# The opening of a transformer-trunk kernel: x tile 0 on another DMA queue, and the first keys, the later x tiles and the value products placed anew

## The chip, the cores and the metric

The kernel runs on all 8 cores of one Trainium2 chip. There is one launch; core c works on batch c // 4 and on a quarter of its 8192 tokens. The metric is the device time of the slowest core in microseconds (us); smaller is better. Time before: 959.02 us, the median of 3 runs (958.67 to 960.21).

## The reference

One layer of an encoder trunk, D = 1024, two batches of 8192 tokens:

```
h = RMSNorm(x) * norm_mix;  P = h @ w_in -> q_A k_A v_A q_B k_B v_B gate_A gate_B
A = 2-D neighbourhood attention (8 heads of 64, q and k RMS-normalised per head)
B = sliding-window attention (8 query heads, 2 key/value heads, q and k normalised)
x = x + (sigmoid(gate_A) * (A @ w_branch_a) + sigmoid(gate_B) * (B @ w_branch_b)) @ w_out
x = x + (silu(h2 @ w_gate) * (h2 @ w_up)) @ w_down,   h2 = RMSNorm(x) * norm_ffn
```

The change touches only the first two lines of it: the norm of x, and the products of the keys and values.

## The kernel before

A core owns 16 tiles of 128 tokens and needs two tiles of neighbours on either side: NE = 20 "x tiles", numbered e = 0 to 19. The program of each engine is written out by hand, engine by engine, with semaphores between them. The stages are: the front (x tiles, keys and values), the queries, attention A with the gate products beside it, attention B, the branch and output products, and the feed-forward part, which is the longest.

In the front each x tile passes through these helpers:

- the load: `load_x` (L1093, POOL's DMA queue, tiles 0 to 6) or `x_load` (L1268, SP's queue, tiles 7 to 19). The weights come through POOL's queue as well (`load_w`, L1089); they are float32 in memory and are cast to bf16 on the way. `WvA` comes in two halves.
- `x_square` (L904, ACT): sum of squares of the tile, into the buffer `hb`
- `x_rstd` (L1097 and L1100, POOL): two tiny operations that turn the sum into 1 / rms
- `h_scale` (L678, DVE): `hb` = x * 1/rms * norm weights (`gvec`), bf16
- `x_turn` (L332, PE): 8 transposes of `hb` into PSUM bank 4, of which there is one; so it waits for the `h_copy` of the tile before it
- `h_copy` (L684, DVE): bank 4 to `hT`, the transposed h
- `v_group` (L341 with WvA, PE): the values; `v_copy` (L912, ACT) and `v_store` (L1274, SP) take them to memory
- `k_group` (L341 with WkA and, for tiles 1 to 18, WkvB, PE): the keys of both attentions. `square` (L922), `reduce` (L694), `invert` (L701), `root` (L935), `normalize` (L717), `turn` (L373, PE) and `turned` (L942) then normalise and transpose them.

`gvec` is made by two small products (L582) that spread the row of norm weights over 128 partitions, and one copy (L824).

The order: a lead-in brings tiles 0 to 4 through `v_group`; then follow 20 "steps", e = 0 to 19, and step e ends with `k_group(e)`. The table `FRONT` (L301) says what else step e has: `FRONT[e] = e + 5` for e < 10, and 11: 15, 13: 16, 15: 17, 17: 18, 19: 19. In step e PE does `x_turn(FRONT[e] + 1)`, `v_group(FRONT[e])`, `turn(e - 2)`, `k_group(e)`; DVE does `h_scale(FRONT[e] + 2)`, `h_copy(FRONT[e] + 1)`, `normalize(e - 1)`, `reduce(e)`, `invert(e)`; ACT does `v_copy(FRONT[e])`, `turned(e - 2)`, `square(e)`, `x_square(FRONT[e] + 4)`, `root(e)`. A step that is not in the table has neither `x_turn` nor `v_group`; it is called short below, the others full. `x_load(e)` waits for `h_scale(e - 5)`. When the steps are over, PE goes straight on to the queries.

Of the kernel before, what the change touches and what calls it, by code (L numbers as in the profile page):

```python
# [5 lines left out]
F32 = mybir.dt.float32  # L6
# [10 lines left out]
NE = 20  # L17
# [66 lines left out]
def build_program():  # L84
# [137 lines left out]
    def sem(name):  # L222
        return nc.alloc_semaphore(name)

    s_setp, s_ident, s_ones = sem("setp"), sem("ident"), sem("ones")
    s_xld = [sem("xld%d" % i) for i in range(8)]
    s_gv, s_cst, s_gbc = sem("gv"), sem("cst"), sem("gbc")
    s_w = {k: sem("w_" + k) for k in w_grp}
    s_vA2 = sem("w_vA2")
# [68 lines left out]


    LEAD = 5  # L300
    FRONT = {e: e + LEAD for e in range(10)}  # L301
    FRONT.update({11: 15, 13: 16, 15: 17, 17: 18, 19: 19})

    def gate_bank(g):
        return 2 + g if g < 2 else 6 + g % 2
# [17 lines left out]
    def pe_program():  # L323
# [185 lines left out]
        def branch(u, c):  # L509
            k = 8 * u + c  # L510
            if c == 0:
                PE.wait_ge(s_oB, 4 * u + 4)
            if u == 0:
                PE.wait_ge(s_xwy[c], 32 if c < NXP else 16)
            if k < 2:
                PE.wait_ge(s_expB, 47)
            else:
                PE.wait_ge(s_t1, k - 1)
            for p in range(4):
                ins = PE.matmul(bank(k % 2), lhsT=WY[c][:, p, :], rhs=QAT[:, 4 * u:4 * u + 4, p, :],  # L520
                                start=(p == 0), stop=(p == 3))
            ins.then_inc(s_ya, 1)
            if k < 2:
                PE.wait_ge(s_expB, 48)
            else:
                PE.wait_ge(s_t2, k - 1)
# [52 lines left out]
        PE.wait_ge(s_scale, 1)  # L579
        PE.wait_ge(s_gv, 16)  # L580
        for half in range(2):
            ins = PE.matmul(bank(half), lhsT=onesrow[:], rhs=grow[:, half * 512:(half + 1) * 512],  # L582
                            start=True, stop=True)
        ins.then_inc(s_gbc, 1)
        x_turn(0)
        v_group(0)
        x_turn(1)
# [4 lines left out]
            if e == 1:  # L592
                x_turn(2)
        for e in range(NE):
            if e in FRONT:
                if FRONT[e] + 1 < NE:
                    x_turn(FRONT[e] + 1)
                v_group(FRONT[e])
            if e >= 2:
                turn(e - 2)  # L600
            k_group(e)
# [71 lines left out]
    def dve_program():  # L673
# [146 lines left out]
        DVE.memset(onesrow[:], 1.0).then_inc(s_scale, 1)  # L820
        DVE.wait_ge(s_setp, 2)
        DVE.tensor_copy(out=ident[:], in_=identf[:]).then_inc(s_ident, 1)
        DVE.wait_ge(s_gbc, 1)
        DVE.tensor_copy(out=gvec[:], in_=bank(0, 2)).then_inc(s_scale, 1)  # L824
        h_scale(0)
        for e in range(LEAD + 1):
            h_copy(e)
            h_scale(e + 1)
        for e in range(NE):
            if e in FRONT:  # L830
                if FRONT[e] + 2 < NE:
                    h_scale(FRONT[e] + 2)
                if FRONT[e] + 1 < NE:
                    h_copy(FRONT[e] + 1)
            if e >= 1:
                normalize(e - 1)
            reduce(e)
            invert(e)
            if e == 0:
                DVE.wait_ge(s_cst, 16)  # L840
                DVE.scalar_tensor_tensor(out=qsA[:], in0=cst[:, 0:1], scalar=8.0, in1=cst[:, 1:2],
                                         op0=ALU.mult, op1=ALU.mult)
# [52 lines left out]

    def act_program():
        def x_square(e):
            if e < NXP:
                ACT.wait_ge(s_xwy[e], 16)
            else:  # L900
                ACT.wait_ge(s_xld[e % 8], 16 * ((e - NXP) // 8 + 1))
            if e >= 4:
                ACT.wait_ge(s_xtr, e - 3)
            ACT.activation(out=hb[e % 4][:], in_=xt[e % 8][:], func=AF.Square,  # L904
                           accum_out=ssqx[:, e:e + 1]).then_inc(s_stat, 1)
# [112 lines left out]
        def silu(u, j):  # L1018
# [3 lines left out]
                ACT.wait_ge(s_u, k - 1)  # L1022
            ACT.activation(out=sgb[s][:], in_=bank(2 * s), func=AF.Silu).then_inc(s_silu, 1)  # L1023

        for e in range(4):
            x_square(e)
        for e in range(LEAD):
            v_copy(e)
            x_square(e + 4)
        for e in range(NE):  # L1030
            if e in FRONT:
                v_copy(FRONT[e])
            if e >= 2:
                turned(e - 2)
            square(e)
            if e in FRONT and FRONT[e] + 4 < NE:
                x_square(FRONT[e] + 4)
            root(e)
        for tt in range(NT):
            square(NE + tt)  # L1040
# [44 lines left out]
    def pool_program():  # L1085
# [70 lines left out]
                               op=ALU.pow).then_inc(s_rs2, 1)  # L1156


        load_x(0)
        load_w("vA", 0, 2)  # L1160
        load_x(1)
        load_w("vA", 1, 2)
# [21 lines left out]
        for e in range(LEAD):  # L1184
            if e in VONES:
                v_ones(e)
            x_rstd(e + 4)
        for e in range(NE):
            if e in FRONT:
                if FRONT[e] + 4 < NE:  # L1190
                    x_rstd(FRONT[e] + 4)
                if FRONT[e] in VONES:
                    v_ones(FRONT[e])
            if 2 <= e < 10 and e % 2 == 0:
                POOL.wait_ge(s_red, e + 1)
                load_w("qA" if e < 6 else "qB", (e // 2 - 1) % 2, 2)
            if e == 12:
                POOL.wait_ge(s_red, e + 1)
                POOL.dma_start(out=tabAsb[:], in_=tabA).then_inc(s_tabA, 16)
                POOL.dma_start(out=tabBsb[:].rearrange("p a b -> p (a b)"), in_=tabB).then_inc(s_tabB, 16)  # L1200
# [64 lines left out]
    def sp_program():  # L1265
# [55 lines left out]
            SP.dma_start(out=x2t[tile % 2][:], in_=out[tile * 128:(tile + 1) * 128, :]).then_inc(s_x2l[tile % 2], 16)  # L1321

        SP.dma_start(out=grow[:], in_=gmix).then_inc(s_gv, 16)
        SP.dma_start(out=cst[:], in_=consts).then_inc(s_cst, 16)
        x_load(7)
        for e in range(LEAD):
            v_store(e)
            x_load(e + 8)
        for e in range(NE):
            if e in FRONT:  # L1330
                v_store(FRONT[e])
                if FRONT[e] + 8 < NE:
                    x_load(FRONT[e] + 8)

        SP.wait_ge(s_proj, NE)
        for i in range(NV):
# [125 lines left out]
```

## Time and profile before

| | |
|---|---|
| median of 3 runs | 959.02 us |
| the profiled execution, its own time | 956.07 us |
| its span, from first to last instruction, slowest core (core 0) | 955.0 us |
| spans of cores 0 to 7 | 955.0, 954.2, 953.8, 952.1, 952.1, 953.7, 952.6, 953.3 us |
| PE busy on core 0 | 932.9 us (98%) |
| DVE, ACT, POOL busy | 395.4, 336.1, 214.8 us |

The page is of core 0; a row names the core where it is another. A busy PE row gives the start, the duration of the group of matmuls and, in brackets, how long PE had been idle before it and what released it. Matmuls overlap by a little: eight products of 128x512 last 1.89 us, and the next group starts 1.73 us after their start.

### The profile page before, as it was taken

Reading aid. Unit: us, or ns where it says so; the run is one execution under the profiler, and the core shown is the slowest. Engines: PE = TensorE matmul, PEld = TensorE weight load, DVE = VectorE, ACT = ScalarE, POOL = GpSimd, SP = SyncE. Lnnn points to the kernel's source line nnn. Section 1 sums busy time; section 2 is a strip of 40 time slices with the busy share of each in tenths; the row PEclk is TensorE's granted clock in tenths of the full one; section 3 lists DMA queues with packets and bytes.
Section 4 is the critical chain, followed back from the end, with each engine's and each line's share of the span. In section 5 each row is a group of like instructions: output and inputs, shape, how many; then the busy total and the mean of one; then the engine's idle time right before and its main releaser. Section 6 shows DMA issues by size and latency. Waiting matters only on the chain.

```text
span 955.0 us, 16529 instructions; the slowest of 8 cores (952.1 to 955.0 us)
## 1 busy us (share of the span) xinstructions
PE 932.9 (98%) x5686; PEld 446.5 (47%) x5686; DVE 395.4 (41%) x622; ACT 336.1 (35%) x561; POOL 214.8 (22%) x290
## 2 busy tenths in 40 slices
PE   4899999999999999999999999999999999999998
PEld 2466644444554444444444444444444444444443
DVE  3476657666555555787843221111111221122111
ACT  3366566377877876023233210011101111011100
POOL 4242048833222322755411400000000000000000
PEclk9899999999999999999999999999999999999999
DMA  8976664488637962799877972200022000310012
GB/s 197 230 179 124 111 127 88 80 159 185 151 80 140 216 144 70 180 247 304 229 164 155 172 116 88 88 1 1 1 98 79 1 1 20 113 45 0 1 45 88
DMA packets 62978, 107.78 MB, mean 113 GB/s; under 512 B 21937, under 2 KB 37809, under 8 KB 62514
## 3 DMA queue, kind: packets, MB, share of 16 engines
q1 hardware_dynamic: 50514, 69.89, 24.3%
q0 software_dynamic: 12384, 36.84, 23.8%
q8 instruction: 48, 0.79, 0.4%
q14 instruction: 32, 0.26, 0.1%
HBM read 107.84 MB, written 27.83 MB: 142 GB/s over the span
## 4 chain that ended last, share of the span: by engine, by line
PE 96%; DMA 2%; DVE 1%; issue 1%; POOL 0%; ACT 0%; DVEq 0%; ACTq 0%; POOLq 0%; SPq 0%
PE ps L574 32%; PE ps L668 16%; PE ps L341 15%; PE ps L464 12%; PE ps L544 6%; PE ps L520 3%; PE ps L528 3%; PE ps L416 2%; PE ps L481 2%; PE ps L440 2%; DMA WvA<-w_va 1%; PE ps L497 1%; PE ps L332 1%; PE ps L556 1%; PE ps L373 1%
## 5 line engine op out<-in xcount | busy, mean ns | idle before, releaser
L574 PE MATMUL ps<-hT,WGU 128*128 128x512 bf16 x1408 | 306.0, 379 | 0.0
L574 PEld LDWEIGHTS ps<-hT,WGU 128*128 128x128 bf16 x1408 | 137.3, 98 | 165.5
L1023 ACT ACTIVATE sgb<-ps 128x512 f32<-128x512 f32 x88 | 52.5, 597 | 359.9 <-PE ps L574 359.9
L818 DVE TENSOR_TENSOR uT<-ps,sgb 128x512 bf16<-128x512 f32 x88 | 60.9, 692 | 247.8 <-ACT sgb L1023 247.8
L668 PE MATMUL ps<-WD,uT 128*128 128x512 bf16 x704 | 152.6, 379 | 0.0
L464 PE MATMUL ps<-hT,wgr 128*128 128x512 bf16 x512 | 133.1, 382 | 0.6 <-DVE qq L717 0.6
L668 PEld LDWEIGHTS ps<-WD,uT 128*128 128x128 bf16 x704 | 68.7, 98 | 83.2
L892 DVE TENSOR_TENSOR x2t<-ps,x2t 128x1024 f32<-128x1024 f32 x16 | 19.6, 1225 | 132.1 <-PE ps L668 132.1
L1131 POOL TENSOR_SCALAR sg<-th 128x512 bf16<-128x512 f32 x64 | 41.3, 649 | 133.7 <-ACT th L972 86.4
L464 PEld LDWEIGHTS ps<-hT,wgr 128*128 128x128 bf16 x512 | 39.5, 97 | 52.0 <-issue 19.5
L956 ACT ACTIVATE PR<-ps 128x768 bf16<-128x768 f32 (+2 forms) x80 | 54.2, 684 | 17.4 <-PE ps L416 14.7
L544 PE MATMUL ps<-Wout,yT 128*128 128x512 bf16 x256 | 60.3, 379 | 0.0
L740 DVE TENSOR_TENSOR PT<-PR,tabAsb 128x256 bf16<-128x256 bf16 (+2 forms) x96 | 42.2, 454 | 30.1 <-ACT PR L956 27.5
L979 ACT ACTIVATE PRb<-ps 128x1024 bf16<-128x1024 f32 x48 | 49.2, 1026 | 15.2 <-PE ps L481 12.1
L694 DVE TENSOR_REDUCE ssq<-sq 128x10 f32<-128x650 f32 (+2 forms) x36 | 36.1, 1003 | 42.5 <-ACT sq L922 42.5
L1147 POOL TENSOR_TENSOR yT<-t1s,t2s 128x512 bf16<-128x512 f32 x32 | 41.4, 1296 | 35.6 <-DVE t2s L794 29.3
L1117 POOL TENSOR_TENSOR rstd<-ssq,mhalf 128x16 f32<-128x16 f32 x16 | 46.4, 2902 | 10.2 <-DVE ssq L694 10.2
L763 DVE TENSOR_TENSOR PTb<-PRb,tabBsb 128x1024 bf16<-128x1024 bf16 x48 | 33.4, 695 | 35.7 <-ACT PRb L979 35.3
L995 ACT ACTIVATE h2b<-xt 128x1024 bf16<-128x1024 f32 x16 | 16.9, 1057 | 82.9 <-DVE xt L802 82.9
L922 ACT ACTIVATE sq<-ps 128x640 f32<-128x640 f32 (+2 forms) x36 | 30.3, 841 | 44.0 <-PE ps L341 44.0
L972 ACT ACTIVATE th<-ps 128x512 f32<-128x512 f32 x64 | 38.2, 597 | 6.3 <-PE ps L464 5.7
L544 PEld LDWEIGHTS ps<-Wout,yT 128*128 128x128 bf16 x256 | 25.0, 98 | 30.0
(107 smaller groups left out, 959.4 us busy)
## 6 DMA issues: line engine op xcount, KB each, us to landing
xt<-xe SPq DMA_DIRECT2D x29, 512.0 KB, 7.3
WGU<-w_gu POOLq DMA_DIRECT2D x22, 512.0 KB, 8.6
gts<-sg SPq DMA_DIRECT2D x64, 128.0 KB, 3.6
gl<-gts SPq DMA_DIRECT2D x32, 256.0 KB, 7.7
out<-xt SPq DMA_DIRECT2D x16, 512.0 KB, 8.3
x2t<-out SPq DMA_DIRECT2D x16, 512.0 KB, 3.4
out<-x2t SPq DMA_DIRECT2D x16, 512.0 KB, 2.6
WD<-w_dn POOLq DMA_DIRECT2D x22, 256.0 KB, 20.2
```

The costliest lines, as they stand in the source:

```text
L341: ins = PE.matmul(pb, lhsT=src[:, c, c0:c0 + 128], rhs=Wsb[group][:, c, :], start=(c == 0), stop=(c == 7))
L464: ins = PE.matmul(bank(gate_bank(g)), lhsT=wgr[q % 4][:, c, :], rhs=hT[:, c, u * 512:(u + 1) * 512], start=(c == 0), stop=(c == 7))
L544: ins = PE.matmul(bank(6 + x % 2), lhsT=yT[u % 2][:, k, i * 128:(i + 1) * 128], rhs=Wout[:, k, half * 512:(half + 1) * 512], start=(k == 0 ...
L574: ins = PE.matmul(bank(2 * s + half), lhsT=WGU[j][:, half, c, :], rhs=hT[:, c, u * 512:(u + 1) * 512], start=(c == 0), stop=(c == 7))
L668: ins = PE.matmul(bank(d0 + c), lhsT=uT[j][:, i * 128:(i + 1) * 128], rhs=WD[j][:, c * 512:(c + 1) * 512], start=(j == 0), stop=(j == NFC ...
L740: ins = DVE.tensor_tensor(out=PT[n % 6][:, :, 64 + c0:64 + c0 + w], in0=pv[:, :, s0:s0 + w], in1=tv[:, :, t0:t0 + w], op=ALU.mult)
L818: DVE.tensor_tensor(out=uT[j][:], in0=bank(2 * s + 1), in1=sgb[s][:], op=ALU.mult).then_inc(s_u, 1)
L956: ACT.activation(out=PR[n % 3][:, 0:4 * nq].rearrange("p (b x) -> p b x", b=2), in_=bank(2 * (n % 2), 2).rearrange("p (b x) -> p b x", b=2 ...
L979: ACT.activation(out=PRb[n % 2][:], in_=bank(b0, 2), func=AF.Exp).then_inc(s_expB, 1)
L1023: ACT.activation(out=sgb[s][:], in_=bank(2 * s), func=AF.Silu).then_inc(s_silu, 1)
L1117: POOL.tensor_tensor(out=rstd[s][:], in0=ssq[s][:], in1=mhalf[:], op=ALU.pow).then_inc(s_rstdq, 1)
L1147: POOL.tensor_tensor(out=yT[(k // 8) % 2][:, k % 8, :], in0=t1s[k % 2][:], in1=t2s[k % 2][:], op=ALU.add).then_inc(s_yadd, 1)
```

## The change

1. x tile 0 is loaded by SP, right behind the row of norm weights and ahead of the small table of constants, with a semaphore of its own; POOL's queue begins with the first half of WvA.
2. ACT runs a one-element Square (into the new tile `early`) before it waits for x tile 0, so the table load stands ahead of that wait.
3. Each half of the spread norm weights signals for itself, and `gvec` is copied in two halves.
4. `FRONT` goes. Four tables say what is placed in which step: values (`V_AT`), `x_turn` and `h_copy` (`XTURN_AT`), `h_scale` (`XSCALE_AT`), `x_square` and `x_rstd` (`XSQ_AT`). The lead-in no longer does `h_scale(6)` and the squares of tiles 6 to 8. Step 0 has no value product and no `x_turn`, step 1 only `v_group(5)`, step 2 only `x_turn(6)`; steps 3 to 12 have `x_turn(e + 4)` and `v_group(e + 3)`; tiles 17, 18, 19 are turned in steps 14, 16, 18.

```diff
+    V_AT = {1: 5}
+    V_AT.update({e: e + 3 for e in range(3, 13)})
+    V_AT.update({14: 16, 16: 17, 18: 18, 19: 19})
+    XTURN_AT = {e: e + 4 for e in range(2, 13)}
+    XTURN_AT.update({14: 17, 16: 18, 18: 19})
+    XSCALE_AT = {e: e + 5 for e in range(1, 12)}
+    XSCALE_AT.update({13: 17, 15: 18, 17: 19})
+    XSQ_AT = {e: e + 6 for e in range(14)}
-    FRONT = {e: e + LEAD for e in range(10)}
-    FRONT.update({11: 15, 13: 16, 15: 17, 17: 18, 19: 19})
...
 # PE
-            if e in FRONT:
-                if FRONT[e] + 1 < NE:
-                    x_turn(FRONT[e] + 1)
-                v_group(FRONT[e])
+            if e in XTURN_AT:
+                x_turn(XTURN_AT[e])
+            if e in V_AT:
+                v_group(V_AT[e])
...
 # DVE
-        DVE.wait_ge(s_gbc, 1)
-        DVE.tensor_copy(out=gvec[:], in_=bank(0, 2)).then_inc(s_scale, 1)
+        for half in range(2):
+            DVE.wait_ge(s_gbc, half + 1)
+            ins = DVE.tensor_copy(out=gvec[:, half * 512:(half + 1) * 512], in_=bank(half))
+        ins.then_inc(s_scale, 1)
...
-                if FRONT[e] + 2 < NE:
-                    h_scale(FRONT[e] + 2)
-                if FRONT[e] + 1 < NE:
-                    h_copy(FRONT[e] + 1)
+            if e in XSCALE_AT:
+                h_scale(XSCALE_AT[e])
+            if e in XTURN_AT:
+                h_copy(XTURN_AT[e])
...
 # ACT
+        ACT.wait_ge(s_scale, 1)
+        ACT.activation(out=early[:], in_=onesrow[0:1, 0:1], func=AF.Square)
...
-            if e in FRONT and FRONT[e] + 4 < NE:
-                x_square(FRONT[e] + 4)
+            if e in XSQ_AT:
+                x_square(XSQ_AT[e])
...
 # POOL and SP
-        load_x(0)
+        SP.dma_start(out=xt[0][:], in_=xe[0:128, :]).then_inc(s_x0, 16)
```

How the order moves. First PE at the end of the lead-in; `hb2` and `hb3` hold x tiles 6 and 7 here, a product with WvA is a `v_group`, one with WkA or WkvB belongs to a `k_group`. Before:

```order
L341 MATMUL ps<-WvA_65,hT_45 128x512 x8
L332 MATMUL ps<-ident_52,hb2_81 128x128 x8
L341 MATMUL ps<-WvA_65,hT_45 128x512 x8
L341 MATMUL ps<-WkA_66,hTh_78 128x512 x8
L332 MATMUL ps<-ident_52,hb3_82 128x128 x8
L341 MATMUL ps<-WvA_65,hT_45 128x512 x8
L341 MATMUL ps<-WkA_66,hTh_78 128x512 x8
L341 MATMUL ps<-WkvB_67,hTh_78 128x256 x8
```

And now:

```order
L349 MATMUL ps<-WvA_66,hT_45 128x512 x8
L349 MATMUL ps<-WkA_67,hTh_79 128x512 x8
L349 MATMUL ps<-WvA_66,hT_45 128x512 x8
L349 MATMUL ps<-WkA_67,hTh_79 128x512 x8
L349 MATMUL ps<-WkvB_68,hTh_79 128x256 x8
L340 MATMUL ps<-ident_52,hb2_82 128x128 x8
L381 MATMUL ps<-ident_52,qn0_93 128x128 x4
L349 MATMUL ps<-WkA_67,hT_45 128x512 x8
```

The keys of tiles 0 and 1 and the values of tile 5 now stand ahead of the turn of tile 6.

Second ACT in step 4 and DVE at the seam of steps 4 and 5 (`xt2` holds tile 10, `xt4` tile 12 and `xt5` tile 13 at this place). ACT, before, squares tile 13:

```order
L922 ACTIVATE sq0_90<-ps 128x10x64
L926 ACTIVATE VB_47<-ps 128x2x64
L904 ACTIVATE hb1_80,ssqx_57<-xt5_73 128x1024
```

and DVE, before, goes on with the scaling of tile 12:

```order
L701 RECIPROCAL ssq1_100<-ssq1_100 128x10
L678 SCALAR_TENSOR_TENSOR hb0_79<-xt4_72,rsx_58,gvec_51 128x1024
L684 COPY hT_45<-ps 128x8x128
L717 TENSOR_TENSOR qn1_93<-ps,rstd1_103 128x640
```

ACT now squares tile 10:

```order
L933 ACTIVATE sq0_91<-ps 128x10x64
L937 ACTIVATE VB_47<-ps 128x2x64
L915 ACTIVATE hb2_82,ssqx_58<-xt2_71 128x1024
```

and DVE now goes on with the scaling of that same tile 10:

```order
L708 RECIPROCAL ssq1_101<-ssq1_101 128x10
L685 SCALAR_TENSOR_TENSOR hb2_82<-xt2_71,rsx_59,gvec_51 128x1024
L691 COPY hT_45<-ps 128x8x128
L724 TENSOR_TENSOR qn1_94<-ps,rstd1_104 128x640
```

A tile's scaling now comes one step after its square, where it came two steps after. Third PE in steps 13 and 14 of the change (`hb1` holds tile 17): step 13 is short, and the turn of tile 17 stands right behind it.

```order
L381 MATMUL ps<-ident_52,qn2_95 128x128 x5
L349 MATMUL ps<-WkA_67,hT_45 128x512 x8
L349 MATMUL ps<-WkvB_68,hT_45 128x256 x8
L340 MATMUL ps<-ident_52,hb1_81 128x128 x8
L349 MATMUL ps<-WvA_66,hT_45 128x512 x8
```

DVE at the same place, where tile 17 is in `xt1`:

```order
L708 RECIPROCAL ssq0_100<-ssq0_100 128x10
L685 SCALAR_TENSOR_TENSOR hb1_81<-xt1_70,rsx_59,gvec_51 128x1024
L724 TENSOR_TENSOR qn0_93<-ps,rstd0_103 128x640
L701 TENSOR_REDUCE ssq1_101<-sq1_92 128x10
L708 RECIPROCAL ssq1_101<-ssq1_101 128x10
```

The scaling of tile 17 stands in the short step 13, behind the reciprocal of step 12. Before, it stood in the full step 11, and the turn of tile 17 two steps later, in 13.

## Rows read from the trace of the kernel before

**Rows 1.** The page: busy time, share of the span and instructions of each engine.

```profile
PE 932.9 (98%) x5686; PEld 446.5 (47%) x5686; DVE 395.4 (41%) x622; ACT 336.1 (35%) x561; POOL 214.8 (22%) x290
```

**Rows 2.** Spans and granted clock by core.

```profile
core 0: 955.0 us, clock 0.996
...
core 2: 953.8 us, clock 0.997
```

**Rows 3.** Timeline, core 0, PE: start, duration, line, operation [idle before].

```profile
31.45 1.89 PE L341 MATMUL ps<-WvA,hT 128*128 128x512 bf16 x8
36.49 1.01 PE L332 MATMUL ps<-ident,hb 128*128 128x128 bf16 x8 [3.15 <-DVE hb L678]
...
46.64 0.56 PE L332 MATMUL ps<-ident,hb 128*128 128x128 bf16 x7
```

**Rows 4.** The same on core 2.

```profile
33.57 1.89 PE L341 MATMUL ps<-WvA,hT 128*128 128x512 bf16 x8
36.36 0.61 PE L332 MATMUL ps<-ident,hb 128*128 128x128 bf16 x8 [0.90 <-DVE hb L678]
...
45.03 0.61 PE L332 MATMUL ps<-ident,hb 128*128 128x128 bf16 x8
```

**Rows 5.** Timeline, core 0, the opening.

```profile
6.80 1.28 ACT L904 ACT_TABLE_LOAD   x1 [6.80 <-DMA xt<-xe]
...
16.41 1.87 PE L341 MATMUL ps<-WvA,hTh 128*128 128x512 bf16 x4 [0.55 <-DMA WvA<-w_va]
```

**Rows 6.** DMA of 0 to 5 us: busy tenths in 40 slices of 0.125 us.

```profile
DMA  0000000000000001000042102735999929976000
```

**Rows 7.** By tile, WvA, WkA and WkvB: time of their issue, and to landing.

```profile
L1089 POOL DMA_DIRECT2D WvA<-w_va x2: 553/560/567, 2.2 to 3.3; - x2
...
DMA to landing us min/median/max: 8.5/10.7/13.0
...
L1089 POOL DMA_DIRECT2D WkA<-w_ka x1: 607/607/607, 14.7 to 14.7; - x1
...
DMA to landing us min/median/max: 14.4/14.4/14.4
...
L1089 POOL DMA_DIRECT2D WkvB<-w_kvb x1: 548/548/548, 15.8 to 15.8; - x1
...
DMA to landing us min/median/max: 22.3/22.3/22.3
```

**Rows 8.** Timeline, core 0, one full step, all engines.

```profile
60.87 1.04 PE L341 MATMUL ps<-WkvB,hT 128*128 128x256 bf16 x8
...
63.76 0.20 ACT L904 ACTIVATION_READ_ACCUMULATOR hb<-xt 128x1 f32 x1
...
64.00 1.25 DVE L678 SCALAR_TENSOR_TENSOR hb<-xt,rsx,gvec 128x1024 bf16<-128x1024 f32 x1
...
65.17 0.68 DVE L684 COPY hT<-ps 128x1024 bf16<-128x1024 bf16 x1
...
66.80 0.61 PE L332 MATMUL ps<-ident,hb 128*128 128x128 bf16 x8
```

**Rows 9.** Timeline, core 0: from a sum of squares to the scaling that waits for it.

```profile
33.62 0.19 ACT L904 ACTIVATION_READ_ACCUMULATOR hb<-xt 128x1 f32 x1
...
34.95 1.28 DVE L678 SCALAR_TENSOR_TENSOR hb<-xt,rsx,gvec 128x1024 bf16<-128x1024 f32 x1 [2.54 <-POOL rsx L1100]
```

**Rows 10.** Timeline, core 0, PE around the short step 10.

```profile
86.13 1.04 PE L341 MATMUL ps<-WkvB,hT 128*128 128x256 bf16 x8
...
89.93 0.61 PE L332 MATMUL ps<-ident,hb 128*128 128x128 bf16 x8
...
94.11 1.04 PE L341 MATMUL ps<-WkvB,hT 128*128 128x256 bf16 x8
95.21 0.44 PE L373 MATMUL ps<-ident,qn 128*128 128x128 bf16 x5
```

**Rows 11.** Windows of 1 us, core 0: span, PE busy (x), granted clock, DMA share, GB/s.

```profile
37.00:38.00 1.00, 1.00 (x7) 0.50 0.92 261
```

More of the change, by code:

```diff
@@ L130, in build_program @@
     qsB = at("qsB", [128, 1], F32, SM + 32)
+    early = at("early", [1, 1], F32, SM + 64)
     sinkexp = at("sinkexp", [128, 8], F32, SM + 96)
@@ L226, in build_program @@
     s_xld = [sem("xld%d" % i) for i in range(8)]
+    s_x0 = sem("x0")
     s_gv, s_cst, s_gbc = sem("gv"), sem("cst"), sem("gbc")
@@ L513, in branch @@
             if u == 0:
-                PE.wait_ge(s_xwy[c], 32 if c < NXP else 16)
+                PE.wait_ge(s_xwy[c], 32 if 0 < c < NXP else 16)
             if k < 2:
@@ L581, in pe_program @@
         for half in range(2):
-            ins = PE.matmul(bank(half), lhsT=onesrow[:], rhs=grow[:, half * 512:(half + 1) * 512],
-                            start=True, stop=True)
-        ins.then_inc(s_gbc, 1)
+            PE.matmul(bank(half), lhsT=onesrow[:], rhs=grow[:, half * 512:(half + 1) * 512],
+                      start=True, stop=True).then_inc(s_gbc, 1)
         x_turn(0)
@@ L827, in dve_program @@
             h_copy(e)
-            h_scale(e + 1)
+            if e < LEAD:
+                h_scale(e + 1)
         for e in range(NE):
-            if e in FRONT:
-                if FRONT[e] + 2 < NE:
-                    h_scale(FRONT[e] + 2)
-                if FRONT[e] + 1 < NE:
-                    h_copy(FRONT[e] + 1)
+            if e in XSCALE_AT:
+                h_scale(XSCALE_AT[e])
+            if e in XTURN_AT:
+                h_copy(XTURN_AT[e])
             if e >= 1:
@@ L897, in x_square @@
         def x_square(e):
-            if e < NXP:
+            if e == 0:
+                ACT.wait_ge(s_x0, 16)
+            elif e < NXP:
                 ACT.wait_ge(s_xwy[e], 16)
@@ L1028, in act_program @@
             v_copy(e)
-            x_square(e + 4)
+            if e + 4 <= LEAD:
+                x_square(e + 4)
         for e in range(NE):
-            if e in FRONT:
-                v_copy(FRONT[e])
+            if e in V_AT:
+                v_copy(V_AT[e])
             if e >= 2:
@@ L1186, in pool_program @@
                 v_ones(e)
-            x_rstd(e + 4)
+            if e + 4 <= LEAD:
+                x_rstd(e + 4)
         for e in range(NE):
[L1189 to L1193, printed above, removed]
+            if e in XSQ_AT:
+                x_rstd(XSQ_AT[e])
+            if e in V_AT and V_AT[e] in VONES:
+                v_ones(V_AT[e])
             if 2 <= e < 10 and e % 2 == 0:
@@ L1329, in sp_program @@
         for e in range(NE):
[L1330 to L1333, printed above, removed]
+            if e in V_AT:
+                v_store(V_AT[e])
+                if V_AT[e] + 8 < NE:
+                    x_load(V_AT[e] + 8)
         SP.wait_ge(s_proj, NE)
```

## The prediction

> **What bounds the kernel now.** I read the page first: PE is busy for 932.9 us of the span of 955.0 [rows 1], so a change of order can give back only the 22 us in which PE stands still, and can add to them. The timeline of PE then shows where most of them lie: ahead of 47 us. From the turn of x tile 8 on, PE goes through the front with hardly a wait, and on into the queries. So I work out when each core reaches the same amount of work, and carry the difference to the end unchanged. The reader should look at two cores, since the slowest one counts [rows 2].
>
> Core 0: the values of tile 4 start at 31.45 and let the next group start at 33.18 (1.73 us later). Then PE waits 3.15 us for tile 6, whose load is late, and tile 8 is turned at 46.64 [rows 3]. In between lie 13.46 us. What PE does there costs 8.67 us where nothing disturbs it: core 2, from 36.36 to 45.03 [rows 4]. So core 0 **loses 4.8 us** here, of which some 1.5 are clock: from the turn of tile 6 to that of tile 8 it needs 10.15 us instead of 8.67, with the granted clock at 0.50, the lower level, after that wait [rows 3, 11]. Core 2 gets there later: 33.57 plus 1.73 is 35.30, and from there to 45.03 it loses only **1.05 us** [rows 4].
>
> In front of that stands the DMA. x tile 0 lands at about 6.8 us and then ACT loads a table for 1.28 us; yet the second half of the first value product waits until 16.41 for WvA [rows 5], issued at 3.3 and landed 13.0 later [rows 7].
>
> **The change part by part.**
>
> *x tile 0 on SP, the early table load, norm weights in halves.* The table load takes 1.28 us out of tile 0's path, and the half copy hides one half of the copy behind the second product. This brings the scaling of tile 0 forward by 2 to 3 us, and I cost it at nothing: the cover is WvA, which ends last at 16.41 [rows 5]. If WvA came much earlier, tile 0 would count. What counts is how much earlier WvA's second half lands; call it s. At best s is the whole transfer of tile 0, which leaves POOL's queue: between the two halves' landings (10.7 and 16.3 [rows 7]) lie 5.55 us for one x tile and one half that is read as float32, twice the bytes; a third is 1.85 us. At worst it is nothing, if the DMA engines only trade one load for another. There is a head start: SP's short transfers move at 2.5 us (slices 20 to 22), POOL's queue starts at 3.0 (slice 24) [rows 6]; that is 0.5 to 0.6. I take **s = 1.2**, halfway between head start and best case. All that follows in the lead-in hangs on WvA and moves by s, and the landings of WkA (29.1) and WkvB (38.1) [rows 7] too, since they stand in the same queue.
>
> The Trainium skill weighs against the best case: by the page "DMA: Bandwidth & Descriptors", section "Queues, rings and completion order", each DMA engine takes turns between the queues that have work. By it tile 0 would take its time from WvA from another queue as well, s would be the head start, and the sum below 0.6 us dearer.
>
> *Keys 0 and 1 and values 5 ahead of the turn of tile 6.* With V the end of the lead-in's issue (33.18 on core 0), PE goes on: WkA landed at 29.1, so keys 0 at V, values 5 at V + 1.73, keys 1 at V + 3.46 and their WkvB part at V + 5.19 = 38.37, where WkvB has just landed (38.1). Nothing waits, and the whole loss above goes: **-4.8** on core 0, **-1.05** on core 2.
>
> *The new waits.* Squares, scaling and copies of a tile now depend on the step just before. Four of them:
>
> First, turn 6. ACT squares tile 6 only after the square of keys 0. In a full step the accumulator is read 2.05 us after the end of the keys (61.91 to 63.96 [rows 8]), without the copy of VB some 1.8. From there to the scaling it takes 1.14 (33.81 to 34.95 [rows 9]), the scaling 1.28, and 0.25 until PE starts. Keys 0 end at V + 1.89, so PE can turn tile 6 at V + 6.36, and is free at V + 6.06: **+0.3**.
>
> Second, turn 7, in step 3. It waits for the copy of tile 6, which on DVE stands behind the scaling of tile 7, and that behind the square of keys 1 on ACT. With T the end of a key group: accumulator T + 2.05, scaling from T + 3.2, the copy starts 1.17 behind the scaling's start and lasts 0.68 [rows 8], plus 0.25: T + 5.3. Here T is V + 6.2, so V + 11.5. PE has only turn 6, turn 0 and keys 2 (0.45 + 0.23 + 2.6) and is free at V + 9.7: **+1.8**.
>
> Third, turns 8 to 16 in the full steps. The same chain gives T + 5.3, while a full step brings PE to its next turn at T + 4.9 (61.91 to 66.80 [rows 8]). Before, the square was made a step earlier, and the scaling started at T + 2.1. The gap is 0.4. A step that was held up gives the next one 0.4 of slack, so it comes every other step. Turn 8 has slack from the short step 2; turns 9, 11, 13, 15 wait: **+1.6**. From below it is nothing; from above 0.4 in each of 8 steps, 3.2. I take the half by this argument.
>
> Fourth, turns 17, 18 and 19. Their scalings stand in the short steps 13, 15, 17, behind the reciprocal of a full step, and end at T + 3.3 (65.25 [rows 8]); with 0.25, T + 3.6. A short step brings PE to the turn at T + 2.8 (87.17 to 89.93 [rows 10]). **+2.5** for three. Zero is possible only if DVE were ahead here, and it is not: its reduction waits for ACT's square in every step.
>
> Given back: before, the turn at the head of step 12 waited until 95.21 instead of 94.99 [rows 10], and step 16 has the like; DVE has no scaling in the steps ahead of the short ones now: **-0.45**.
>
> New waits together: 0.3 + 1.8 + 1.6 + 2.5 - 0.45 = **5.75 us** on every core.
>
> *Nothing for:* loads of tiles 8 to 19 (issued steps ahead; SP's loads of tiles 11 and 12 go out some us later, behind scalings 6 and 7, and are squared in steps 5 and 6), value stores, the rest of the program, whose order is the same.
>
> **The sum.** Core 0: 955.0 - 4.8 + 5.75 - 1.2 = 954.75. Core 2: 953.8 - 1.05 + 5.75 - 1.2 = 957.3, the slowest now. Before, a core that came late out of the lead-in caught up, as the others waited for tile 6; now lateness goes through to the end. So the slowest core goes from 955.0 to 957.3, +2.3. That stands against the profiled execution (956.07); its span and the median of the runs, 959.02, differ by 4 us for reasons that the change does not touch. **959.0 + 2.3 = 961.3 us.** A measurement of this kernel tells about 0.2% (1.9 us) from no change, so this is only just beyond it.
>
> **The rivals.**
>
> *Faster: DVE keeps ahead of PE.* If ACT, POOL and DVE pass tiles on faster than the rows say, so that waits three and four do not show, 5.75 becomes 1.65 and core 2 ends at 953.2, -1.8; core 0 at 950.7. With s at its best, 956.6 us. For it: the gap of wait three is only 0.4. Against: wait four follows from one row and PE's own step. The point from which it decides is a scaling that starts at T + 2.8 in full steps and ends by T + 2.5 in short ones. 957.2 us, chance 0.2.
>
> *The clock falls at turn 7.* On core 0 a wait of 3.15 us was followed by the lower clock [rows 3, 11], at a price of 1.5. The new wait of 1.8 us is shorter; core 2's 0.90 was followed by full speed [rows 4]. 962.8 us, chance 0.2.
>
> *The change does not bring WvA earlier.* The queues share the DMA engines, which are full; s is 0 to 0.6. 961.9 to 962.5 us, chance 0.15. The rule of the Trainium skill on taking turns (same page and section) speaks for this one.
>
> *Tile 0's time leaves the queue wholly.* s = 1.85: 960.7 us, chance 0.1.
>
> The forecast itself has 0.35. The range takes in s and the half of wait three on either side and the faster rival's centre: 957.0 to 963.4. Faster by over 0.2% (below 957.1) is part of the first rival and errors of my own: 0.18. Within 0.2% (957.1 to 960.9) are the rest of that rival, the best s, and the lower part of my case: 0.30. Slower: 0.52.
>
> **What would show it.** In the profile after: ACT's first table load before 3 us and WvA's second half landing 0.6 to 1.9 us earlier; no wait between values 4 and keys 1; a wait of PE of 1.5 to 2 us ahead of the turn of tile 7, on DVE's copy; waits of about 0.4 us at every other turn up to tile 16, and about 0.8 at those of tiles 17, 18, 19, on DVE's scaling. I am wrong if PE turns tiles 9 to 16 without a wait, if the three late waits are missing, or if the slowest core is one that was fast before for a reason beyond 130 us.

## The result, and the profile after

The changed kernel took **961.2 us** (median of 20 runs, 959.0 to 964.0), the kernel before beside it 959.0 (20 runs): ratio **1.0025**, 95% interval 1.0017 to 1.0032. It is slower by about 2.3 us (0.25%); the interval excludes no change, though only just. The forecast was 961.3. One term behind it was wrong all the same, and other things had to make up for it; that is what the experiments are about.

In the page of the profile after, the slowest core is now core 4: busy time of PE, to be held against [rows 1].

```profile
span 959.9 us, 16533 instructions; the slowest of 8 cores (955.0 to 959.9 us)
...
PE 934.5 (97%) x5686; PEld 446.8 (47%) x5686; DVE 396.6 (41%) x623; ACT 337.1 (35%) x562; POOL 205.5 (21%) x289
```

PE does the same matmuls and stands still for 25 us instead of 22. The spans by core, against [rows 2]:

```profile
core 0: 957.2 us, clock 0.997
...
core 2: 957.5 us, clock 0.999
...
core 4: 959.9 us, clock 0.998
```

The forecast had 954.75 for core 0, which is 2.5 less than measured, and 957.3 for core 2, which is 0.2 less. Core 4 is special in this execution: by the waits of its PE it also lost 2.5 us after the front (1.3 for DVE's `xt`, 1.2 for `h2b`), behind a late load around 425 us. In the 20 runs core 2 is the slowest most often (6 times), core 4 five times.

Now the opening of core 0 after (all engines; start, duration, engine, line, operation, [idle before]), against [rows 5]:

```profile
1.39 1.28 ACT L1037 ACT_TABLE_LOAD   x1 [1.39 <-DVE onesrow L827]
1.47 0.38 SPq L1337 DMA_DIRECT2D xt<-xe  x1
1.55 0.66 POOL L1103 DMA_DIRECT2D WvA<-w_va  x1 [0.87 <-POOLq L85]
...
6.11 1.06 ACT L915 ACTIVATE hb<-xt 128x1024 bf16<-128x1024 f32 x1 [3.22 <-DMA xt<-xe]
...
8.51 1.28 DVE L685 SCALAR_TENSOR_TENSOR hb<-xt,rsx,gvec 128x1024 bf16<-128x1024 f32 x1 [1.28 <-POOL rsx L1114]
```

The change does what it says: the table is loaded at 1.39, and tile 0 is scaled at 8.51, two microseconds sooner than before (10.50). These are the rows of before, core 0, for that scaling, for the first half of the first value product and for the second value product:

```profile
10.50 1.28 DVE L678 SCALAR_TENSOR_TENSOR hb<-xt,rsx,gvec 128x1024 bf16<-128x1024 f32 x1 [2.72 <-POOL rsx L1100]
...
13.99 1.87 PE L341 MATMUL ps<-WvA,hTh 128*128 128x512 bf16 x4 [1.05 <-DVE hTh L684]
...
20.07 1.89 PE L341 MATMUL ps<-WvA,hTh 128*128 128x512 bf16 x8 [0.94 <-DVE hTh L684]
```

And this is PE of the same core now, from the first value product to the turn of tile 7, against [rows 3, 5]:

```profile
12.00 1.87 PE L349 MATMUL ps<-WvA,hTh 128*128 128x512 bf16 x4 [1.05 <-DVE hTh L691]
16.00 1.87 PE L349 MATMUL ps<-WvA,hTh 128*128 128x512 bf16 x4 [2.13 <-DMA WvA<-w_va]
17.66 1.06 PE L340 MATMUL ps<-ident,hb 128*128 128x128 bf16 x8
19.66 3.54 PE L349 MATMUL ps<-WvA,hTh 128*128 128x512 bf16 x8 [0.94 <-DVE hTh L691]
...
33.03 1.89 PE L349 MATMUL ps<-WvA,hT 128*128 128x512 bf16 x8
34.76 1.89 PE L349 MATMUL ps<-WkA,hTh 128*128 128x512 bf16 x8
...
39.94 1.04 PE L349 MATMUL ps<-WkvB,hTh 128*128 128x256 bf16 x8
41.50 0.61 PE L340 MATMUL ps<-ident,hb 128*128 128x128 bf16 x8 [0.52 <-DVE hb L685]
...
46.17 0.61 PE L340 MATMUL ps<-ident,hb 128*128 128x128 bf16 x8 [1.20 <-DVE hT L691]
```

The first half of the first value product starts two microseconds sooner than before (12.00 for 13.99), the second only when WvA has landed: 16.00 for 16.41. The gain in front has become idle time, 2.13 us for 0.55. And the next value product lasts 3.54 us where before it had 1.89. That is the pace of the lower clock level, and PE has it from its start in both kernels: each half of the first value product, four products, takes 1.87 us, before and after. What differs is how long it stays. The granted clock in the windows of 20 to 23 us reads 1.00, but the trace's record of it begins only at 23.03 us on this core (at 19.07 before), just where the pace doubles; so for this stretch the level is read from the durations. The lead-in ends later (34.76) than before (33.18), not sooner. From 33.03 on, the waits stand where the forecast has them: none between values 4 and keys 1, a short one at the turn of tile 6, 1.20 at that of tile 7, which is less than was forecast.

The tile WvA on core 0, issue and landing, against [rows 7]:

```profile
L1103 POOL DMA_DIRECT2D WvA<-w_va x2: 550/607/664, 1.6 to 2.7; - x2
...
DMA to landing us min/median/max: 8.6/10.8/13.1
```

The second half is issued at 2.7 instead of 3.3 and lands 13.1 later: 15.8, for 16.3 before. On the mean of the 8 cores the landing is 15.85 after and 15.76 before: nothing gained.

Last, PE of core 0 further on, against [rows 8, 10]:

```profile
56.64 0.61 PE L340 MATMUL ps<-ident,hb 128*128 128x128 bf16 x8 [0.20 <-DVE hT L691]
...
67.11 0.61 PE L340 MATMUL ps<-ident,hb 128*128 128x128 bf16 x8 [0.20 <-DVE hT L691]
...
77.58 0.61 PE L340 MATMUL ps<-ident,hb 128*128 128x128 bf16 x8 [0.21 <-DVE hT L691]
...
88.05 0.61 PE L340 MATMUL ps<-ident,hb 128*128 128x128 bf16 x8 [0.20 <-DVE hT L691]
...
101.92 0.61 PE L340 MATMUL ps<-ident,hb 128*128 128x128 bf16 x8 [0.72 <-DVE hb L685]
...
110.73 0.61 PE L340 MATMUL ps<-ident,hb 128*128 128x128 bf16 x8 [0.72 <-DVE hb L685]
...
119.55 0.61 PE L340 MATMUL ps<-ident,hb 128*128 128x128 bf16 x8 [0.72 <-DVE hb L685]
```

These are the turns of tiles 9, 11, 13, 15 and of 17, 18, 19. A turn that does not wait starts 0.87 us after the WkvB group of the step before (60.82 to 61.69). The one at 56.64 comes 1.24 after it (55.40), so the wait costs 0.37 and not the 0.20 in the bracket, since a matmul's end overlaps the next; the one at 101.92 comes 1.76 after it (100.16): 0.89. The reader should measure such waits from start to start.

The chain behind the 56.64, core 0, step 4 of the change:

```profile
50.35 1.04 PE L349 MATMUL ps<-WkvB,hT 128*128 128x256 bf16 x8
...
52.29 1.06 ACT L915 ACTIVATE hb<-xt 128x1024 bf16<-128x1024 f32 x1
...
53.24 0.20 ACT L915 ACTIVATION_READ_ACCUMULATOR hb<-xt 128x1 f32 x1
...
54.61 1.28 DVE L685 SCALAR_TENSOR_TENSOR hb<-xt,rsx,gvec 128x1024 bf16<-128x1024 f32 x1 [1.05 <-POOL rsx L1114]
...
55.81 0.68 DVE L691 COPY hT<-ps 128x1024 bf16<-128x1024 bf16 x1
```

With T = 51.39, the end of the keys, the accumulator ends at T + 2.05, the scaling starts at T + 3.2, and PE turns at T + 5.25: the three numbers of the forecast (2.05, 3.2, 5.3).

### The profile page after: what moved, and what is told of

Same layout as the page of the kernel before. It is cut to its first block, busy times and chain, and to the rows that moved or that the text cites. A ratio compares the mean times of both kernels' runs of the same rounds, so it can differ in the third digit from the quotient of the medians.

```text
span 959.9 us, 16533 instructions; the slowest of 8 cores (955.0 to 959.9 us)
## 1 busy us (share of the span) xinstructions
PE 934.5 (97%) x5686; PEld 446.8 (47%) x5686; DVE 396.6 (41%) x623; ACT 337.1 (35%) x562; POOL 205.5 (21%) x289
## 4 chain that ended last, share of the span: by engine, by line
PE 88%; DMA 5%; DVE 2%; issue 2%; ACT 1%; POOL 1%; DVEq 0%; ACTq 0%; POOLq 0%; SPq 0%
PE ps L582 32%; PE ps L675 16%; PE ps L472 13%; PE ps L349 12%; PE ps L552 4%; PE ps L424 2%; PE ps L528 2%; PE ps L536 2%; PE ps L448 2%; PE ps L489 2%; DMA xt<-xe 2%; DMA out<-xt 2%; DMA WvA<-w_va 1%; PE ps L505 1%; PE ps L340 1%
## 5 line engine op out<-in xcount | busy, mean ns | idle before, releaser
L1145 POOL TENSOR_SCALAR sg<-th 128x512 bf16<-128x512 f32 x64 | 41.2, 646 | 132.8 <-ACT th L983 89.5
```

Source lines behind the costliest of these rows:

```text
L1145: POOL.tensor_scalar(out=sg[g % 3][:], in0=th[g % 3][:], scalar1=0.5, scalar2=0.5, op0=ALU.mult, op1=ALU.add).then_inc(s_sig, 1)
```

## The experiments

Two theories about the loss. **Placement:** the squares that come only one step ahead of their scaling, and the scalings in short steps, cost PE 5.7 us of new waits and give back less than that. **Opening:** the loss, or a part of it, comes from the opening. In the table the ratio is to the kernel before, measured on the same chip. Then come mean values over the 8 cores of the profiled execution: when WvA's second half has landed, V (end of the lead-in), and the start Q of the first query product. WvA, V and Q are of one execution each. The last column is the mean of the 8 cores' spans over the timed executions that the ratio rests on, less that of the kernel before, with its standard error.

| run | ratio (95%) | WvA | V | Q | cores' mean, us |
|---|---|---|---|---|---|
| before | 1 | 15.76 | 33.67 | 124.58 | |
| after | 1.0025 (1.0017 to 1.0032) | 15.85 | 34.04 | 128.05 | |
| e1_start_only | 0.9995 (0.9986 to 1.0005) | 15.44 | 33.40 | 124.60 | -0.3 ± 0.15 |
| e2_place_only | 1.0023 (1.0013 to 1.0033) | 15.74 | 33.25 | 127.74 | +2.5 ± 0.15 |
| e3_square_early | 1.0011 (1.0002 to 1.0020) | 15.45 | 33.33 | 124.56 | +0.5 ± 0.18 |
| e4_late_scale | 1.0013 (1.0004 to 1.0022) | 15.47 | 33.99 | 126.81 | +1.9 ± 0.13 |
| e5_both | 0.9974 (0.9963 to 0.9984) | 15.47 | 34.16 | 123.70 | -2.4 ± 0.19 |
| e6_keys0_first | 0.9974 (0.9964 to 0.9985) | 15.76 | 33.28 | 122.73 | -2.1 ± 0.13 |
| e7_both_old_start | 0.9964 (0.9951 to 0.9977) | 15.62 | 32.76 | 121.81 | -3.1 ± 0.16 |
| e12_repaired_again | 0.9972 (0.9961 to 0.9984) | 15.80 | 32.82 | 121.77 | -2.7 ± 0.16 |
| e10_fill | 0.9967 (0.9955 to 0.9978) | 15.65 | 33.05 | 122.79 | -3.0 ± 0.25 |
| e8_before_again | one execution | 15.64 | 33.08 | 124.70 | |
| e9_no_x0_load | one execution | 13.98 | 32.74 | 121.36 | |

**Opening alone, placement alone.** The first is the kernel before with parts 1 to 3 of the change, the second the kernel after without them:

```diff
+        ACT.wait_ge(s_scale, 1)
+        ACT.activation(out=early[:], in_=onesrow[0:1, 0:1], func=AF.Square)
...
-        load_x(0)
...
+        SP.dma_start(out=xt[0][:], in_=xe[0:128, :]).then_inc(s_x0, 16)
```

> The kernel before with the opening of the change alone (x tile 0 on SP, early table load, norm weights in halves), order table as before. My theory now: the DMA engines are full, so the second half of WvA lands as before (15.3 to 16.3 us), the first value product only waits longer between its halves (2 us instead of 0.5), and the start of the first query product stays at 124.6 us in the mean of the cores (before) within 0.5; ratio to before 1.000 within 0.001. Forecast's theory (s = 1.2): WvA lands about 1 us earlier and the time falls by 0 to 1.2 us (0.1%). A third: the longer wait leaves the clock low, the second value product takes 3.5 us on most cores, and the time rises by up to 1.5 us.

> The placement tables of the change with the opening of before. If the placement is the cause: the same waits as in the change (turn 7 about 1.4 us, four of 0.36, three of 0.88), first query product at 127.5 to 128.5 us in the mean, ratio to before 1.0025 to 1.0035. If the opening has a part in the loss, it is less than the 1.0025 of the change.

Measured: the opening alone changes nothing that can be told (0.9995, interval across 1), the placement alone loses what the change loses (1.0023 against 1.0025). So the placement is the cause. The trace of the placement alone has the waits of the change as well: on core 1 a bracket of 1.54 us at the turn of tile 7, 0.20 at four turns of full steps, and 1.10, 0.72 and 0.72 at those of tiles 17, 18 and 19; why the first of these three is 0.4 longer than in the change is open. WvA with the new opening in the old placement lands at 15.44, 0.3 sooner, and V moves by 0.3; by Q, 124.60 against 124.58, nothing is left of it, since the cores that come early wait for tile 6. (The mean of the cores is 0.3 ± 0.15 us lower, too little to build on.) Core 0 of the opening alone:

```profile
30.14 1.89 PE L343 MATMUL ps<-WvA,hT 128*128 128x512 bf16 x8
36.48 1.01 PE L334 MATMUL ps<-ident,hb 128*128 128x128 bf16 x8 [4.45 <-DVE hb L679]
```

It reaches the end of the lead-in at 31.87, 1.3 us before the kernel before, and turns tile 6 at the same 36.48.

**The new waits, taken away one kind at a time.** The squares (with `x_rstd`) go back to two steps ahead of their scaling; and the scalings of tiles 17, 18 and 19 go from the short steps 13, 15, 17 into the full ones 12, 14, 16.

```diff
 e3_square_early
-    XSQ_AT = {e: e + 6 for e in range(14)}
+    XSQ_AT = {e: e + 7 for e in range(13)}
...
+        x_square(LEAD + 1)
...
+        x_rstd(LEAD + 1)
 e4_late_scale
-    XSCALE_AT.update({13: 17, 15: 18, 17: 19})
+    XSCALE_AT.update({12: 17, 14: 18, 16: 19})
```

> The change with x_square and x_rstd one step earlier (XSQ_AT e + 7, tile 6 in the lead-in). My theory: the scaling no longer waits for the square of the step before, so the four waits of 0.36 vanish, turn 6 waits for nothing and turn 7 waits 0.7 instead of 1.4: 2.8 us less than the change, ratio to before about 1.000. Rival (DVE itself is too slow at that place): the four waits stay and the time is that of the change.

> The change with the scalings of tiles 17, 18, 19 in the full steps 12, 14, 16 instead of the short ones 13, 15, 17. My theory: the three waits of 0.88 vanish and waits of 0.2 come at the turns behind the full steps; 2 to 2.6 us less than the change, ratio to before about 1.0005. Rival: the late waits move to another place of the same size, the time is that of the change.

Measured, in Q less V, mean of the cores (94.0 in the kernel after): 91.2 with the early squares, 92.8 with the late scalings. With the early squares the timeline of PE on core 0 has these waits left, in the steps:

```profile
42.86 0.61 PE L340 MATMUL ps<-ident,hb 128*128 128x128 bf16 x8 [0.71 <-DVE hT L691]
...
97.15 0.61 PE L340 MATMUL ps<-ident,hb 128*128 128x128 bf16 x8 [0.72 <-DVE hb L685]
```

The last of these comes again, as long, at 105.96 and 114.78. The four waits of full steps are gone (4 x 0.37), so is that at tile 6, and that at tile 7 is smaller by 0.5. With the late scalings the three of 0.89 are gone, but the head of step 13 (the `turn` of tile 11) now waits where it didn't, for DVE's `normalize`:

```profile
88.00 0.61 PE L340 MATMUL ps<-ident,hb 128*128 128x128 bf16 x8 [0.20 <-DVE hT L691]
...
99.29 0.44 PE L381 MATMUL ps<-ident,qn 128*128 128x128 bf16 x5 [1.02 <-DVE qn L724]
```

By starts, that wait costs 1.2 of the 2.7 that went, which leaves 1.4 on core 0 and 1.2 on the mean. This is less than the 2 to 2.6 us that were expected: the rival, that the waits move to another place, was right for nearly half of them. In the ratio each half of the repair is about halfway back to before (1.0011, 1.0013). The mean of the cores tells them apart better: it is 2.5 us above before with the placement alone, 0.5 with the early squares and 1.9 with the late scalings, so the squares give back 2.0 us and the scalings 0.6.

**Both together, and only the gain of the change.** `e5_both` has both edits. `e6_keys0_first` asks for the useful core of the change: it is the kernel before, in which PE alone does keys 0 ahead of the step loop, with no table touched.

```diff
 e6_keys0_first
+        k_group(0)
         for e in range(NE):
...
-            k_group(e)
+            if e > 0:
+                k_group(e)
```

> The change with both repairs: squares one step earlier, scalings of tiles 17 to 19 in the full steps. In the run with the squares alone the front took 91.2 us from the end of the lead-in (V) to the first query product, in the change 94.0; in the run with the late scalings alone 92.8, because turn 11 waited 1.0 us for a scaling that waited for its sum. If the waits add up as single causes: with the sum ready, 91.2 - 2.64 + 0.2 to 0.5 = 88.8 to 89.1 us, mean first query product at 122.3 us, ratio to before 0.9975 to 0.999. Rival (the slack is used up elsewhere, by DVE, which is busy most of a short step): 90 us or more, ratio 1.000.

> The kernel before with nothing changed but the keys of tile 0 ahead of the turn of tile 6 on PE. If PE's idle time ahead of tile 6 is what there is to win: cores that waited 3 us for tile 6 win up to 1.7 us and the low clock after it (1.5), cores that came late win nothing; mean first query product at 123.3 to 124 us (before 124.6), ratio 0.998 to 0.9995, and no wait appears in the steps. Rival: the keys only push the turn of tile 6 back, no change.

> As the run with both repairs, with the opening of before (x tile 0 on POOL's queue, table load late, one copy of the norm weights). If the opening is worth nothing: the same time as the run with both repairs within 0.1%, WvA's second half at 15.4 to 15.9 us in the mean on both. If the opening's longer wait between the halves of the first value product lowers the clock: fewer cores with a second value product of 3.5 us here than there, and this kernel faster by up to 0.1%.

Measured: all three are faster than the kernel before, by 0.26%, 0.26% and 0.36%. In `e5_both` core 0 has a single wait left from the turn of tile 6 on:

```profile
45.18 0.61 PE L340 MATMUL ps<-ident,hb 128*128 128x128 bf16 x8 [0.71 <-DVE hT L691]
```

and Q less V is 88.6 there: the 93.8 of the kernel after less 2.7 for the waits that the squares made (1.5, 0.7 and 0.5) and 2.7 for the three late ones would be 88.4. That is core 0; on the mean of the cores Q less V is 89.5, since cores 3 and 5 came so early that they waited for WkvB (3.21 and 1.86 us). The new wait of `e4_late_scale` does not come back. There the scaling of tile 17 waits 1.03 us for its `x_rstd` and starts 3.37 us after the turn that opens step 12; here it waits for nothing and starts 2.26 us after it (core 0). The two repairs add up, and the sum of waits in the forecast is confirmed from its other side: without the waits, the same change of place gains.

In `e6_keys0_first`, core 0:

```profile
32.31 1.89 PE L341 MATMUL ps<-WkA,hTh 128*128 128x512 bf16 x8
35.68 0.61 PE L332 MATMUL ps<-ident,hb 128*128 128x128 bf16 x8 [1.48 <-DVE hb L680]
...
38.31 0.61 PE L332 MATMUL ps<-ident,hb 128*128 128x128 bf16 x8 [0.29 <-DVE hT L686]
```

Keys 0 fill the wait for tile 6, 1.48 us of it are left (3.15 before, [rows 3]), and the turn behind it lasts 0.61 and not 1.01: the clock stays up (all eight cores have 0.61 there). The expectation put this kernel at 0.998 or more, with no wait in the steps; it is faster, 0.9974, and has the short wait of 0.29. One group of eight products in another place is worth 2.1 us.

**What a tile in SP's queue takes from WvA.** The load of x tile 0 is left out; DVE fills that tile with zeros instead, so the 128 rows of it count as zero.

```diff
 e9_no_x0_load (on e5_both)
-        SP.dma_start(out=xt[0][:], in_=xe[0:128, :]).then_inc(s_x0, 16)
+        DVE.memset(xt[0][:], 0.0).then_inc(s_x0, 16)
```

> The kernel with both repairs without the load of x tile 0: DVE fills that tile with zeros instead, so the rows of that tile count as zero. It measures what the bytes of tile 0 cost WvA. If the DMA engines are full from the start, WvA's second half lands earlier by what a tile takes (1.85 us by the rows of before, 1.4 to 1.9 allowed), at 13.6 to 14.2 us in the mean, and the value products of the lead-in move with it. If the queue of POOL is what limits (it writes its own descriptors), it lands where it does now, 15.4 to 15.9, as tile 0 is no longer in that queue.

Measured: WvA's second half lands at 13.98 instead of 15.47, 1.5 us sooner. So tile 0's bytes cost WvA 1.5 us while they come through SP's queue, and the table shows what they cost in POOL's own queue: over six profiles with the old opening WvA lands at 15.72 on the mean, over five with the new one at 15.54. Moving the tile is worth 0.2, leaving it out 1.5. Where WvA does land sooner, the lead-in follows as the forecast says: V comes at 32.74 for 34.16 in these two profiles.

**Is it the gap that keeps PE at its slow pace?** In the old opening the second value product took some 3.5 us instead of 1.89 on 10 of 48 cores (six profiles, the two repeats among them), in the new one on 25 of 40 (five profiles). In all 13 profiles the first turn takes 1.01 us on every core, and the second value product is slow exactly on those cores whose record of the clock begins behind its start (104 of 104). So the question is when PE leaves the pace of its start. By the two shares V should come (25/40 - 10/48) x 1.7 = 0.7 us later with the new opening, an estimate; the means of V over these profiles are 33.78 and 33.14, 0.6 apart. `e10_fill` is `e5_both` with four products whose result nobody reads, put where PE waits for WvA's second half:

```diff
+                    for i in range(4):
+                        PE.matmul(bank(0), lhsT=ident[:], rhs=Wsb["vA"][:, i, :], start=True, stop=True)
```

> The kernel with both repairs and the new opening, with 4 products of 128x512 more on PE (identity times WvA into the free bank 0, results unused) between the halves of the first value product, where PE otherwise waits 2 us for WvA. In the runs so far the second value product ran at the lower clock (3.5 us instead of 1.89) on 25 of 40 cores with the new opening and on 7 of 32 with the old one, while WvA landed 0.2 us earlier with the new. If the wait between the halves is what keeps the clock low: at most 2 of 8 cores with 3.5 us, end of the lead-in V at 32.3 to 32.9 us in the mean (34.2 in the run with both repairs), ratio to before 0.9955 to 0.997. Rival (the split of cores is chance or due to the earlier start): 4 or more cores at 3.5 us, ratio as with both repairs, 0.9974.

> The kernel with both repairs and the old opening, once more, on this chip: ratio 0.996 to 0.997 again, below 1 and below the change, WkvB's landing of 37 to 38 us being what its earliest cores now wait for. If the first value of 0.9964 was chance: 0.998 or more.

> The kernel before, unchanged: a second profile of it, against which waits beyond 131 us can be held. If the profile of before is typical: first query product at 124.2 to 125.0 us in the mean, a wait of 2.5 to 5 us of PE for tile 6 on 4 or more cores, a rest of 828 to 830 us behind it on most cores.

Core 0 of `e5_both`:

```profile
16.20 1.87 PE L349 MATMUL ps<-WvA,hTh 128*128 128x512 bf16 x4 [2.56 <-DMA WvA<-w_va]
...
19.86 3.57 PE L349 MATMUL ps<-WvA,hTh 128*128 128x512 bf16 x8 [0.94 <-DVE hTh L691]
```

and of `e10_fill`:

```profile
12.64 1.70 PE L349 MATMUL ps<-WvA,ident 128*128 128x512 bf16 x4
15.31 1.02 PE L351 MATMUL ps<-WvA,hTh 128*128 128x512 bf16 x4 [0.97 <-DMA WvA<-w_va]
...
17.73 1.89 PE L351 MATMUL ps<-WvA,hTh 128*128 128x512 bf16 x8 [0.94 <-DVE hTh L693]
```

With PE kept busy, 7 of 8 cores do the second product in 1.89 us, where `e5_both` had 2 of 8, and V comes at 33.05 instead of 34.16 (the profiled execution of `e5_both` was the second slowest of its 12, so 34.16 may be high). Of these 1.1 us a part is lost again: a core that comes early finds WkvB not landed (2.42, 2.75, 1.08 and 0.38 us on cores 1, 4, 5, 6), and behind the two longest of these waits the keys run slow as well. What is left is 0.9967 against 0.9974 with overlapping intervals, so the filling is shown in the trace and not in the time. The opening itself costs 0.65 ± 0.21 us in the repaired placement (`e5_both` less `e7_both_old_start`, mean of the cores), where no wait for tile 6 absorbs it; against `e12_repaired_again`, the same kernel as `e7_both_old_start` measured again, it is only 0.3 ± 0.26. That repeat has 0.9972, just outside the 0.996 to 0.997 that were expected. The two measurements, 0.9964 and 0.9972, put this kernel some 0.3% below the kernel before, and none says which of the four kernels between 0.9964 and 0.9974 is the best. `e8_before_again` took 956.8 us once; of its lead-in more below.

## Why the prediction was right, and where one step was wrong

*The waits: right.* Forecast per core 0.3, 1.8, 1.6, 2.5 and -0.45: 5.75 us. Measured on core 0: 0.7, 1.4, 1.5, 2.7, and the -0.45 came too (the heads of the short steps, now 13, 15 and 17, have no wait): 5.8. Turn 6 was put 0.4 too low and turn 7 as much too high. That is one error and not two: turn 7 is bound by the chain of squares, scaling and copy (it comes at V + 11.4, forecast V + 11.5), and a later turn 6 only takes from the wait in front of it. The argument that a held-up step gives the next one its slack was right to the turn: tiles 9, 11, 13 and 15 wait, 8, 10, 12, 14 and 16 don't.

*The waits removed: right.* From V to Q core 0 needed 92.7 us before and 93.8 after, +1.1, where the forecast has -4.8 + 5.75 = +0.95; core 2 89.0 and 93.6, +4.6, where it has -1.05 + 5.75 = +4.7. One thing it left out: WkvB "has just landed" holds for a core with a late V. On cores 3, 6 and 7, PE waited for it 0.66, 0.17 and 1.82 us.

*WvA sooner by s = 1.2: wrong, the step that failed.* Its bounds were sensible (1.85 by the transfer's share, where 1.5 is measured without the bytes; and 0), but the choice "halfway between head start and best case" had nothing behind it: WvA lands 0.1 us later on the mean of the cores in the change, 0.2 sooner over all kernels. The rival "the change does not bring WvA earlier" holds, and even its 0.6 for the head start is more than was seen. What counted was the bytes ahead of 16 us, not their queue. The rule that stood beside it is that of the Trainium skill, page "DMA: Bandwidth & Descriptors", section "Queues, rings and completion order": an engine takes turns between the queues that have work. These landings agree with it: from SP's queue too, tile 0 cost WvA 1.5 us (15.47 with it, 13.98 without). The turns themselves no row here shows.

*And V moved the other way.* It was to follow WvA and come 1.2 sooner; the profile has it 0.4 later on the mean of the cores, 1.6 later on core 0, and over the five and six profiles above it is 0.6 later with the new opening. The forecast costed tile 0's earlier scaling "at nothing", with WvA as its cover. The cover held, but the idle time moved between two halves of a product, and behind it PE kept its slow pace on 5 cores instead of 3. A slow second product costs 1.7 us where it happens. The forecast has no term for this.

*Why the total came out near.* With s at 0 the sum would have been 962.5, and with V 0.4 later, as in the profile, 962.9. The measured 961.2 is 1.3 and 1.7 less. On core 2, the one that the forecast took for the slowest, the spans show how the errors met: V came 0.3 later and not 1.2 sooner (+1.5), V to Q was right to 0.1, and behind Q the core needed 828.3 us instead of 829.5 (-1.2), for which the forecast has no term. On the mean of the cores that rest is 828.8 before and 828.5 after, so "carry the difference to the end unchanged" holds to 0.3 us there, but not on a single core. A part of the miss is the execution that the sum was made against: it had 956.07 us, less than each of the 20 runs beside the change (957.5 and more), and its cores had needed 90.9 us from V to Q on the mean, where those of `e8_before_again` needed 91.6 and those of `e1_start_only`, with the same placement, 91.2. The loss that the change removes was read from an execution that had less of it than another, by 0.3 to 0.7 us. That all this makes up for s and V to such a degree is luck, and the rest, 0.6 us or more, stays open: with one profile of each I can't tell it from the scatter of single cores.

*The rivals.* "DVE keeps ahead of PE" is refuted by the seven waits above. "The clock falls at turn 7" did not happen behind waits of 1.20 to 1.93 us: the value product behind that wait has 1.67 to 1.89 us on all cores, and the granted clock stays at 1.00 on core 0 (windows of 1 us: span, PE, PEld, DVE, ACT and POOL busy, clock, DMA share, GB/s):

```profile
46.00:47.00 1.00, 0.78 (x9) 0.67 (x11) 1.00 (x3) 1.00 (x2) 0.00 (x0) 1.00 0.99 59
47.00:48.00 1.00, 1.00 (x6) 0.48 (x5) 0.71 (x2) 0.12 (x2) 0.66 (x2) 1.00 0.28 61
```

"Tile 0's time leaves the queue wholly" is refuted by WvA's landing.

## What to carry to other kernels

A wait in front of a late load can be filled with work that is ready, but each helper must keep its distance to its consumer: most of the gain (2.1 of some 2.9 us) came from one product group moved on one engine, the loss from squares one step later and scalings in steps that were too short to hide them. Count the distance in steps for each such chain, and work out when it ends in a full and in a short step; that was right here to 0.4 us per wait. A transfer moved to another queue still moves its bytes beside the others: here the move gave WvA 0.2 us and leaving the tile out 1.5. Cost such a move at zero until a row shows a gain.

## What the runs showed of the hardware

- PE starts at the slow pace in all 13 profiles (first turn 1.01 us, later ones 0.61); what differs is how long it stays there. Where it waits 1.3 to 2.9 us between the halves of the first value product (the new opening), the second product is slow on 25 of 40 cores; where it waits at most 0.6 us there, and on most cores not at all, on 10 of 48; with four products for nothing in the gap on 1 of 8. But the gap is not all: in `e9_no_x0_load` it is slow on 7 of 8 cores, with gaps of 0.6 to 2.2 us. Whether the earlier first half matters too, and why some cores escape, was not told apart.
- The length of a wait alone does not always say whether the clock falls. In the lead-in PE waits 2.24 us for tile 3 on every core of every profile (2.27 at most). In 69 of 104 cases the granted clock fell to 0.50 during that wait or in the 1.4 us behind it, in 28 it did not, and in 7 it had not risen yet. Core 0 of before, where the windows show 0.50 from 26 us on, and core 5:

```profile
24.65 0.61 PE L332 MATMUL ps<-ident,hb 128*128 128x128 bf16 x8 [2.24 <-DVE hb L678]
25.09 2.82 PE L341 MATMUL ps<-WvA,hT 128*128 128x512 bf16 x8
```

```profile
23.93 0.61 PE L332 MATMUL ps<-ident,hb 128*128 128x128 bf16 x8 [2.24 <-DVE hb L678]
24.37 1.89 PE L341 MATMUL ps<-WvA,hT 128*128 128x512 bf16 x8
```

- It is the same with the waits for tiles 6 and 7 and for WkvB, at 35 to 47 us. Behind all of those of 3.15 us and more (up to 4.45) the products ran slow, behind none of 1.93 us or less, and between 2.42 and 3.08 some did (2.42, 2.45, 2.65, 2.75) and others did not (2.42, 2.56, 2.60, 2.62, 2.91, 2.99, 3.08). The turn right behind a wait can still be fast when the clock falls a moment later, so look at the product as well: in `e8_before_again`, core 4, wait 3.34 us, the turn took 0.61 and the value product 3.46, with the granted clock at 0.50 from 36 us on. In `e6_keys0_first`, where the waits for tile 6 are 1.9 us at most, no core was slow behind them. In `e5_both`, core 3, 3.21 us for WkvB were followed by a slow stretch, and the keys took 3.30 us instead of 1.89:

```profile
39.88 1.86 PE L349 MATMUL ps<-WkvB,hTh 128*128 128x256 bf16 x8 [3.21 <-DMA WkvB<-w_kvb]
...
42.82 3.30 PE L349 MATMUL ps<-WkA,hT 128*128 128x512 bf16 x8
```

- So a core that comes out of the lead-in early can end late: core 3 had V at 31.3, the earliest with core 5, and Q at 125.2, the latest of the eight.
